# A decoder layer on eight cores: the weight stream in transfers of 2 MB with rows of 16 KB, five slots for eleven places

### What is the reference?

```python
def token_mixer(u, conv_state, gla_state, n_lead, w_in, conv_w, w_a2, b_a2, gn_w, w_o):
    proj = u @ w_in
    cb, cc, cx, q, k, v, g, a1, ga, gb = jnp.split(proj, idx, axis=-1)
    conv_out, conv_new = short_conv(cc * cx, conv_state, conv_w)
    y_a = cb * conv_out
    gk = jax.nn.log_sigmoid((a1 @ w_a2 + b_a2).astype(jnp.float32)) / GATE_NORM
    ...                                  # gated linear attention over q, k, v, gk gives o, gla_new
    y_b = o * jax.nn.silu(g)
    m = jax.nn.sigmoid(ga) * y_a + jax.nn.sigmoid(gb) * y_b
    return m @ w_o, conv_new, gla_new
...                                      # then LayerNorm, squared-ReLU MLP (w1, w2), LayerNorm
```

### What was edited?

Two units that follow each other in the order of use lie side by side in DRAM, as one row of 16 KB per partition, at a pitch of 16 KB and 256 bytes, and come as one transfer of 2 MB. The ring has ten places, taken as five slots of two, and a slot is filled again when both of its units are used up. The first pair, the last pair and the pairs with a VS unit still come as transfers of single units, from a tensor of their own, `w_one`, which has no gap between its rows. There is one landing semaphore per slot in place of one per place; the first unit has its own, and so have the two halves of the last.

```diff
-PITCH = UNIT + 64
+PITCH = 2 * UNIT + 64
-PLACES = 11
+PLACES = 10
+SLOTS = PLACES // 2
...
+PAIRS = len(UNITS) // 2
+SINGLE = [m for m in range(PAIRS) if m in (0, PAIRS - 1) or "VS" in (UNITS[2 * m][0], UNITS[2 * m + 1][0])]
+WIDE = [m for m in range(PAIRS) if m not in SINGLE]
...
-def wait_landed(engine, landed, last_landed, hf):
-
-    if hf == 2 * len(UNITS) - 1:
-        engine.wait_ge(last_landed, 16)
+def wait_landed(engine, landed, first_landed, last_landed, hf):
+
+    m = hf // 4
+    if hf < 2:
+        engine.wait_ge(first_landed, 16)
+    elif hf >= 2 * len(UNITS) - 2:
+        engine.wait_ge(last_landed[hf % 2], 16)
     else:
-        engine.wait_ge(landed[hf // 2 % PLACES], 16 * (hf // 2 // PLACES + 1))
+        engine.wait_ge(landed[m % SLOTS], sum(increments(k) for k in range(m % SLOTS, m + 1, SLOTS)))
...
-            def load_unit(n):
-                if n >= PLACES:
-                    sp.wait_ge(half_done, 2 * (n - PLACES) + 2)
+            def load_unit(n, landing):
                 kind, j, i = UNITS[n]
-                source = w_vs[j, :, :, :] if kind == "VS" else w[SHARED_OF[kind, j, i], :, 0:UNIT].rearrange("p (h x) -> p h x", h=2)
-                to = raw[:, n % PLACES, :, :]
...
+                source = w_vs[j, :, :, :] if kind == "VS" else w_one[ALONE_OF[kind, j, i], :, :, :]
+                sp.dma_start(raw[:, n % PLACES, :, :], source).then_inc(landing, 16)
+
+            def load_pair(m):
+                if m >= SLOTS:
+                    sp.wait_ge(half_done, 4 * (m - SLOTS) + 4)
+                n, landing = 2 * m, landed[m % SLOTS]
+                if m in WIDE_OF:
+                    to = raw[:, n % PLACES:n % PLACES + 2, :, :]
+                    source = w[WIDE_OF[m], :, 0:2 * UNIT].rearrange("p (u h x) -> p u h x", u=2, h=2)
+                    sp.dma_start(to, source).then_inc(landing, 16)
+                elif m == 0:
+                    load_unit(n, first_landed)
+                    load_unit(n + 1, landing)
+                elif m == PAIRS - 1:
+                    load_unit(n, landing)
+                    for half in range(2):
+                        sp.dma_start(raw[:, (n + 1) % PLACES, half, :], w_one[ALONE_OF[UNITS[n + 1]], :, half, :])\
+                            .then_inc(last_landed[half], 16)
                 else:
+                    load_unit(n, landing)
+                    load_unit(n + 1, landing)
...
-            for n in range(2, len(UNITS)):
-                load_unit(n)
+            for m in range(1, PAIRS):
+                load_pair(m)
```

More of the change, by code:

```diff
@@ L226 @@
 TURN_OF = {item: n for n, item in enumerate(TURNS)}
-SHARED = [item for item in UNITS if item[0] != "VS"]
-SHARED_OF = {item: n for n, item in enumerate(SHARED)}
+PAIRS = len(UNITS) // 2
+SINGLE = [m for m in range(PAIRS) if m in (0, PAIRS - 1) or "VS" in (UNITS[2 * m][0], UNITS[2 * m + 1][0])]
+WIDE = [m for m in range(PAIRS) if m not in SINGLE]
+WIDE_OF = {m: n for n, m in enumerate(WIDE)}
+ALONE = [item for m in SINGLE for item in UNITS[2 * m:2 * m + 2] if item[0] != "VS"]
+ALONE_OF = {item: n for n, item in enumerate(ALONE)}
 DENSE = [(kind, j) for kind, j, i in UNITS if i == 0]
@@ L243, with increments, build @@
 SPLIT_OF = {hf: p for p, hf in enumerate(SPLIT)}
-def wait_landed(engine, landed, last_landed, hf):
-    if hf == 2 * len(UNITS) - 1:
-        engine.wait_ge(last_landed, 16)
-    else:
-        engine.wait_ge(landed[hf // 2 % PLACES], 16 * (hf // 2 // PLACES + 1))
-def build(nc, x_own_in, x_pre_in, w, w_vs, wa1, wa2, params, st_conv, s0, masks, lev_mask, eye, fold_in, y, gla_p, gla_s, tails):
+def increments(m):
+    return 32 if m in SINGLE and 0 < m < PAIRS - 1 else 16
+def wait_landed(engine, landed, first_landed, last_landed, hf):
[4 more added lines that the diff above has]
+        engine.wait_ge(last_landed[hf % 2], 16)
+    else:
+        engine.wait_ge(landed[m % SLOTS], sum(increments(k) for k in range(m % SLOTS, m + 1, SLOTS)))
+def build(nc, x_own_in, x_pre_in, w, w_one, w_vs, wa1, wa2, params, st_conv, s0, masks, lev_mask, eye, fold_in, y, gla_p, gla_s, tails):
     with ExitStack() as ctx:
@@ L397, in build @@
         bank_clear = sem("bank_clear")
-        landed = [sem(f"landed{i}") for i in range(PLACES)]
-        last_landed = sem("last_landed")
+        landed = [sem(f"landed{i}") for i in range(SLOTS)]
+        first_landed = sem("first_landed")
+        last_landed = [sem(f"last_landed{i}") for i in range(2)]
         hi_ready = sem("hi_ready")
@@ L525, in _ @@
         def _(sp):
-            def load_unit(n):
-                if n >= PLACES:
-                    sp.wait_ge(half_done, 2 * (n - PLACES) + 2)
+            def load_unit(n, landing):
                 kind, j, i = UNITS[n]
-                source = w_vs[j, :, :, :] if kind == "VS" else w[SHARED_OF[kind, j, i], :, 0:UNIT].rearrange("p (h x) -> p h x", h=2)
-                to = raw[:, n % PLACES, :, :]
-                if n == len(UNITS) - 1:
-                    sp.dma_start(to[:, 0, :], source[:, 0, :]).then_inc(landed[n % PLACES], 16)
-                    sp.dma_start(to[:, 1, :], source[:, 1, :]).then_inc(last_landed, 16)
-                else:
-                    sp.dma_start(to, source).then_inc(landed[n % PLACES], 16)
+                source = w_vs[j, :, :, :] if kind == "VS" else w_one[ALONE_OF[kind, j, i], :, :, :]
[16 more added lines that the diff above has]
+                            .then_inc(last_landed[half], 16)
+                else:
+                    load_unit(n, landing)
+                    load_unit(n + 1, landing)
             sp.dma_start(x_own[:, :, :], x_own_in[:, :, :]).then_inc(own_landed, 16)
@@ L542, in _ @@
                 sp.dma_start(x_pre[:, 4 * i:4 * i + 4, :], x_pre_in[:, 4 * i:4 * i + 4, :]).then_inc(x_landed[i], 16)
-            load_unit(0)
-            load_unit(1)
+            load_pair(0)
             sp.dma_start(wa1_sb[:, :, :], wa1[:, :, :]).then_inc(gate_landed, 16)
@@ L605, in slab_unit @@
                 for half in range(2):
-                    wait_landed(pe, landed, last_landed, 2 * unit + half)
+                    wait_landed(pe, landed, first_landed, last_landed, 2 * unit + half)
                     for kk in range(SK // 2):
@@ L885, in split_high @@
                         act.wait_ge(half_done, SPLIT[p - PARTS] + 1)
-                    wait_landed(act, landed, last_landed, hf)
+                    wait_landed(act, landed, first_landed, last_landed, hf)
                     nc.scalar.activation(w_hi[:, p % PARTS, :], raw[:, n % PLACES, half, :], ACT.Copy).then_inc(hi_ready, 1)
@@ L1558, in weight_units, with tile @@
 def weight_units(w_in, w_o, w1, w2):
-    out = np.zeros((len(SHARED), P, PITCH), np.float32)
-    def tile(a):
-        return a.reshape(2, -1, P, a.shape[1]).transpose(2, 0, 1, 3).reshape(P, UNIT)
     matrix = {"wo": w_o, "up": w1, "down": w2}
     base = {"V": WV, "Q": WQ, "cc": CC, "cx": CX, "cb": CB, "ga": WGA, "g": WG, "gb": WGB}
-    for n, (kind, j, part) in enumerate(SHARED):
-        rows = slice(part * SK * P, (part + 1) * SK * P)
+    def tile(kind, j, part):
+        rows, cols = slice(part * SK * P, (part + 1) * SK * P), slice(j * SLAB, (j + 1) * SLAB)
         if kind == "K":
-            out[n, :, 0:UNIT] = tile(w_in[:, WK + j * P:WK + (j + 1) * P])
+            a = w_in[:, WK + j * P:WK + (j + 1) * P]
         elif kind in matrix:
-            out[n, :, 0:UNIT] = tile(matrix[kind][rows, j * SLAB:(j + 1) * SLAB])
+            a = matrix[kind][rows, cols]
         else:
-            out[n, :, 0:UNIT] = tile(w_in[rows, base[kind] + j * SLAB:base[kind] + (j + 1) * SLAB])
-    return out
+            a = w_in[rows, base[kind]:][:, cols]
+        return a.reshape(2, -1, P, a.shape[1]).transpose(2, 0, 1, 3).reshape(P, UNIT)
+    wide = np.zeros((len(WIDE), P, PITCH), np.float32)
+    for n, m in enumerate(WIDE):
+        for u in range(2):
+            wide[n, :, u * UNIT:(u + 1) * UNIT] = tile(*UNITS[2 * m + u])
+    return wide, np.stack([tile(*item) for item in ALONE]).reshape(len(ALONE), P, 2, HALF)
 def state_units(w_in, c):
@@ L1627 @@
     a = {name: np.asarray(v) for name, v in inputs.items()}
+    wide, alone = weight_units(a["w_in"][0], a["w_o"][0], a["w1"][0], a["w2"][0])
     shared = {
-        "w": weight_units(a["w_in"][0], a["w_o"][0], a["w1"][0], a["w2"][0]),
+        "w": wide,
+        "w_one": alone,
         "wa1": np.ascontiguousarray(a["w_in"][0][:, WA:WA + RANK].reshape(KT, P, RANK).transpose(1, 0, 2)),
@@ L1653 @@
     nc = _bacc.Bacc("TRN2", target_bir_lowering=False, num_devices=NCORES)
-    order = ["x_own", "x_pre", "w", "w_vs", "wa1", "wa2", "params", "st_conv", "s0", "masks", "lev_mask", "eye", "fold"]
+    order = ["x_own", "x_pre", "w", "w_one", "w_vs", "wa1", "wa2", "params", "st_conv", "s0", "masks", "lev_mask", "eye", "fold"]
     args = [nc.dram_tensor(f"in_{n}", maps[0][n].shape, F32, kind="ExternalInput").ap() for n in order]
```

### What does the profiler show before the change?

One profiled execution on the slowest core, in us unless ns is written; L12 is line 12 of the kernel. 1 busy time (PEld: TensorE's weight loads), 2 busy tenths in 40 slices (PEclk: granted clock), 3 DMA queues, 4 the chain that ended last, 5 costly groups with the idle time before them and its releaser, 6 DMA issues.

```text
span 907.2 us, 8119 instructions; the slowest of 8 cores (904.5 to 907.2 us)
## 1 busy us (share of the span) xinstructions
PE 695.7 (77%) x3386; PEld 267.7 (30%) x3386; DVE 148.7 (16%) x339; ACT 132.0 (15%) x231; POOL 17.3 (2%) x37
## 2 busy tenths in 40 slices
PE   5778898999999997877767676776776656666665
PEld 3223654575554332211222221222222211111111
DVE  5541153323331001211100211000000000000002
ACT  2243425312202221100110000000000000000000
POOL 2000000000000000100100000000000000000000
PEclk9998899999999999999999999999989999999998
DMA  8999999999999999999999999999999999999992
GB/s 262 335 338 332 335 332 332 333 335 330 336 329 333 336 337 332 319 329 321 334 325 340 337 337 334 338 338 335 341 332 336 340 332 332 342 337 338 334 338 78
DMA packets 42803, 295.67 MB, mean 326 GB/s; under 512 B 4901, under 2 KB 5686, under 8 KB 7824
## 3 DMA queue, kind: packets, MB, share of 16 engines
q1 hardware_dynamic: 41248, 290.24, 95.7%
q0 software_dynamic: 1520, 4.92, 1.5%
HBM read 292.45 MB, written 2.69 MB: 325 GB/s over the span
## 4 chain that ended last, share of the span: by engine, by line
DMA 71%; PE 22%; DVE 3%; SPq 2%; ACT 1%; issue 1%; ACTq 0%; DVEq 0%
DMA raw<-in_w 71%; PE dbank L609 11%; PE dbank L667 3%; PE dbank L669 2%; PE dbank L668 2%; SPq L536 1%; DVE w_lo L1113 1%; PE tbank L731 1%; PE g L808 1%; ACT w_hi L887 1%; PE g L655 0%; PE g L792 0%; PE g L788 0%; DVE dec L1212 0%; ACT dec L945 0%
## 5 line engine op out<-in xcount | busy, mean ns | idle before, releaser
L609 PE MATMUL dbank<-raw,x_own 128*38 128x512 f32 x832 | 196.2, 599 | 23.6 <-DMA raw<-in_w 23.5
L609 PE MATMUL dbank<-raw,hid 128*36 128x512 f32 x512 | 122.1, 598 | 67.8 <-DMA raw<-in_w 67.8
L609 PE MATMUL dbank<-raw,act_s 128*38 128x512 f32 x512 | 126.6, 617 | 57.9 <-DMA raw<-in_w 57.7
L609 PEld LDWEIGHTS dbank<-raw,x_own 128*38 128x38 f32 x832 | 45.9, 115 | 135.3 <-issue 95.3
L1053 ACT ACTIVATE y_all<-dbank 102x512 f32<-102x512 f32 (+1 forms) x49 | 29.2, 595 | 305.4 <-PE dbank L609 304.3
L609 PEld LDWEIGHTS dbank<-raw,hid 128*36 128x36 f32 x512 | 26.8, 112 | 157.3 <-DMA raw<-in_w 80.3
L609 PEld LDWEIGHTS dbank<-raw,act_s 128*38 128x38 f32 x512 | 27.8, 116 | 142.0 <-DMA raw<-in_w 63.3
L667 PE MATMUL dbank<-big,w_hi 128*128 128x278 f32 x160 | 49.4, 309 | 9.3 <-DVE w_lo L1113 9.3
L669 PE MATMUL dbank<-big,w_lo 128*128 128x278 f32 x160 | 48.3, 302 | 0.0
L668 PE MATMUL dbank<-big,w_hi 128*128 128x278 f32 x160 | 48.3, 302 | 0.0
L609 PE MATMUL dbank<-raw,ax 128*36 128x512 f32 x128 | 32.8, 638 | 14.8 <-DMA raw<-in_w 14.8
(11 more groups left out here) (246 smaller groups left out, 454.4 us busy)
## 6 DMA issues: line engine op xcount, KB each, us to landing
raw<-in_w SPq DMA_DIRECT2D x271, 1024.0 KB, 32.2
raw<-in_w_vs SPq DMA_DIRECT2D x2, 1024.0 KB, 29.5
z<-in_s POOLq DMA_DIRECT2D x4, 512.0 KB, 11.7
out_gla_s<-z POOLq DMA_DIRECT2D x4, 512.0 KB, 11.0
x_pre<-in_x_pre SPq DMA_DIRECT2D x4, 480.0 KB, 9.6
raw<-in_w SPq DMA_DIRECT2D x2, 512.0 KB, 28.0
x_own<-in_x_own SPq DMA_DIRECT2D x1, 304.0 KB, 3.1
out_y<-on SPq DMA_DIRECT2D x4, 72.0 KB, 1.7
```

What stands on the lines that cost most here:

```text
L609: ins = nc.tensor.matmul(bank[at:at + n, :], tokens[:, kt, :], raw[:, unit % PLACES, half, kk * SLAB:(kk + 1) * SLAB], start=kt == kk, sto ...
```

### What were the times without the change?

| what | value |
|---|---|
| time, median of three (lowest to highest) | 913.16 us (910.07 to 917.34) |
| the profiled execution: time | 909.03 us |
| its span, slowest core (all cores) | 907.2 us (904.5 to 907.2) |
| busy: TensorE matmul, VectorE, ScalarE | 695.7, 148.7, 132.0 us |
| DMA, all queues | 295.67 MB, mean 326 GB/s |
| DMA packets under 8 KB | 7824 |
| granted TensorE clock, mean by core | 0.968 to 0.987 |

### Did it help?

The edit cost 0.7% of the run time.

| what | before | after |
|---|---|---|
| median of 19 executions each (lowest to highest) | 910.71 us (907.55 to 918.64) | 920.27 us (914.56 to 937.41) |
| ratio after to before, 95% interval | | 1.007 (1.0044 to 1.0097) |
| span of the profiled execution, by core | 904.5 to 907.2 us | 899.9 to 913.7 us |
| granted TensorE clock, mean by core | 0.968 to 0.987 | 0.876 to 0.937 |

The change made the kernel slower by 0.7%.

What follows compares the result with a forecast made beforehand. The prediction took the weight stream as the bound: bytes over rate plus a 27 us compute tail. With the same bytes, 0 us for longer rows and no cost from coarser waits, it forecast 912 us, range 898 to 926.

Steps and rivals of the forecast that it cites:

- the sum: Whole kernel: same bytes moved, no fixed packet cost saved by longer rows, coarser waiting harmless; change of 0 us.
- Bound by the weight stream: Whole kernel: time is 290.24 MB over the rate, DMA share 1.00 at 332 to 337 GB/s, plus a 27 us tail.
- the queue should not run dry: Weight queue: pairs issued up to 6 us later still leave about 9 us of queued work, so no loss.
- end is set by the last pair: TensorE may idle up to 3 us longer before a pair; the last pair stays single units, so the tail stays.
- The queue's room: Ring refilled by pairs: shortest issue to landing 15.6 us, 6 us less leaves about 9 us of queued work.
- No price for a packet: Weight stream: 47.9 ns per KB for large packets, 44 for small ones, so longer rows save 0 us.
- The rival: 100 to 300 us: lumps make TensorE fall behind, queue runs dry, some 5% lost, 923 us; slower by over 1%: 0.25.

Runs made afterwards that it cites:

- the first four experiments: On one chip: kernel before with lumps alone 1.0051, with slots alone 0.9954; changed kernel with 8 KB packets 1.0077, with pairs only from 300 us 0.9994.

### Why was the prediction wrong?

The forecast was 912 us, in effect no change, with 898 to 926 us as its range. The medians were 920.27 us and 910.71 us, and the ratio was 1.007 (1.0044 to 1.0097), slower by 0.7%. The time lies inside the range, but the kernel moved the other way, and the ground given for no change was wrong on both sides of the sum: a gain of 0.7 to 0.9% in the rate and a somewhat larger loss, both put at nothing. That the total came within 1% is luck.

**Bound by the weight stream: right.** Before, the DMA share was 1.00 at 332 to 337 GB/s in the stretches that were read, from 100 to 300 us and from 700 to 880 us.

**The step that failed: "the queue should not run dry", and TensorE's "end is set by the last pair".** The prediction let TensorE wait a few microseconds longer for each pair and took that to cost nothing. The waits did come; what costs is what they do to TensorE's speed. The main cause of the slower time is this chain: TensorE gets its data in lumps of two units and works in bursts; pairs of cores are then granted a clock of 0.81 for 130 us or more, and more often than before; between 100 and 300 us, where TensorE was 93 to 97% busy already, it falls behind the stream and frees its buffers late; and the transfer queue runs dry, to a DMA share of 0.93 and 300 GB/s on the slowest core between 200 and 300 us. That core spans 913.7 us; a core of the same execution without the 0.81 spans 899.9 us. With the lumps put alone into the kernel before, with its eleven places and its 8 KB rows, the mean clock by core was 0.85 to 0.91, the rate fell from 335 to 309 GB/s in the same stretch on a core at 0.81, and the kernel took 1.0051 of the time before (1.0002 to 1.0101). A core over 913 us was there in 9 of those 10 executions, against 15 of 31 of the kernel before and 4 of 10 with the slots alone.

**The queue's room: right for the slots alone, wrong with the lumps.** The prediction found about 9 us of queued work left after the coarser release of buffers. With the release of slots changed alone this held: the ratio was 0.9954 (0.99 to 1.0008), and the shortest time from issue to landing was 8.2 to 14.8 us on the six cores without the 0.81 up to 300 us. It failed in two ways. Where the 0.81 came before 300 us the shortest landing was 5.9 us with eleven places and 4.9 us with ten, and the queue was dry. And with lumps and slots together it ran short without any time at 0.81 as well: 6.4 us on a core of the changed kernel that moved 319 GB/s from 100 to 200 us at a clock of 0.96.

**No price for a packet: mis-sized.** The prediction compared the 8 KB packets of one queue with the smaller ones of another and put the gain of longer rows at 0 us. Measured, the rate from 500 to 700 us was 339 to 340 GB/s on all eight cores with 16 KB packets and 336 to 338 with 8 KB packets, before the change and also when the changed kernel was given 8 KB packets again, in transfers of 1 MB. By the means over the cores that is 0.7 to 0.9%. Whether the packets or the longer transfers bring it, no run tells apart. With TensorE's lag taken away (one product of the K and VS units left out) the change made the kernel faster: 0.9941 of the time before, while leaving the same product out of the kernel before gave 1.0009. The Trainium skill, page "DMA: Bandwidth & Descriptors", section "Why small descriptors are slow (HBM only)", gives a fixed overhead of about 3 cycles per packet beside one cycle per 32 bytes; an estimate from that is 3 of 259 cycles for 8 KB and 3 of 515 for 16 KB, a gain of 0.6%. The 0.7 to 0.9% of this case are near it.

**The rival was named and given too little weight.** The prediction's strongest other side was TensorE falling behind between 100 and 300 us and the queue running dry there, at 923 us. That is what happened on the slow cores, at 920 us for the whole. It said that the lumps might make TensorE fall behind, but not how: it didn't see that the granted clock would fall.

**Where the chain holds, and what is open.** The 0.81 is a matter of the chip and the execution too. On another chip, where the profiled execution of the changed kernel had no time at 0.81, it took 0.9997 of the time before (0.9983 to 1.001), and with one product left out 0.9971 (0.9954 to 0.9988). So the step from 0.9997 to 1.007 goes with the 0.81, though it was seen between chips and not on one. Within the changed kernel on the chip of the result it is seen between cores: those with a mean clock of 0.92 or more had a median span of 904.2 us and the others 912.1 us. Some 0.3%, from 0.9997 to 0.9971, is a lag of TensorE without the 0.81. Why the change is worth 0.7% on one chip with the product left out and 0.3% on another stays open. The direct test, less work for TensorE on a chip with long stretches at 0.81, wasn't made; one execution without a trace hints at its outcome, in which, with the product left out, four cores with a mean clock of 0.82 to 0.84 spanned only 2 to 7 us more than the median core of the other executions. In the kernel before, and with the slots alone, some pairs of cores ended over 913 us too, and with the slots alone a trace shows the 0.81 and the dry queue behind it (0.89 and 283 GB/s). The lumps make it more frequent: in the profiled executions on the chip of the result and on the one of the first four experiments, the 0.81 lay on none and four of eight cores in the two kernels without lumps, and on six, eight, eight and eight in the four with them. Why a lumpy load brings it about wasn't shown by any run.

The Trainium skill, page "TensorE: Matmul & The Clock Gate", section "Seeing it yourself", describes a limit on peak current that takes a whole die to 13/16 of the clock, 0.81, when three of its cores run dense matmuls. The level agrees with the trace. Its reach doesn't: here cores 0, 1, 6 and 7 were at 0.81 from 100 to 200 us and cores 2 to 5 at 0.96 to 1.00, so it came in pairs of cores. Nor does the condition: in the kernel before, all eight cores were 97% busy from 200 to 300 us at a clock of 1.00. Here the measurements decide.

### What carries over to other kernels?

A longer transfer buys a better rate (here 0.7 to 0.9% for 2 MB in rows of 16 KB against 1 MB in rows of 8 KB), but it also sets the grain at which the consumer gets its data; in a stage where the consumer is over 90% busy, keep the landings fine, and use the long transfers where it has slack. With single units up to 300 us and pairs behind them the median core spanned 903.1 us against 905.6 us before the change, though the time of the whole, 0.9994 (0.9933 to 1.0055), shows no gain yet. Check the room of a ring at the lowest clock that the consumer may be granted, not at the clock of one good profile, and with all parts of a change together: with lumps alone and with slots alone the cores without the 0.81 kept 330 to 335 GB/s from 100 to 300 us, with both together one such core fell to 319. On a kernel of many cores compare the cores of one execution with each other: the core that escaped a disturbance shows what the change is worth.

### What was not expected of the hardware?

- A third level of the granted clock, 0.81, beside 0.5 and 1.00 (1.2 and 2.4 GHz), for 130 to 450 us in all on the cores that had long stretches of it, and always shared by two neighbouring cores (0 and 1, 2 and 3, and so on) at nearly the same times. In it a burst of 16 matmuls took 4.40 us instead of 3.63 us.
- The same low clock cost nothing that can be seen from 400 us on: cores 2 and 3 of the changed kernel were at 0.79 to 0.84 up to 700 us with a DMA share of 1.00 and 332 to 340 GB/s.
- Packets of 16 KB moved 339 to 340 GB/s where those of 8 KB moved 336 to 338, with the DMA share at 1.00 in both: a full share of busy time doesn't mean that the rate can't rise.
- The kernel before took 912.78, 895.72 and 901.38 us on three chips, a spread of 1.9%, larger than anything the change did. With the same 8 KB rows, from 500 to 700 us, the rate was 336 to 338 GB/s on one chip and 340 to 341 on another, so rates too are only compared on one chip.
